# Opening of a streaming-encoder layer: the second narrow slab moved ahead of three query slabs, squares kept in place

## Chip, cores and metric

One Trainium2 chip; the same program runs on 8 NeuronCores at once. The metric is the device time of the slowest core in microseconds (us). TensorE is PE in the profile, VectorE is DVE, ScalarE is ACT, GpSimd is POOL and SyncE, which issues the large loads, is SP.

## The reference, as far as it matters

One encoder layer on x (512 tokens, 2048 features), float32: RMSNorm and one combined input projection `h @ w_in` whose columns feed four head groups (retention, gated linear attention, stick-breaking attention, gated DeltaNet), an output projection, cross-attention into 256 memory tokens, a squared-ReLU MLP, a final RMSNorm. The change touches only the first step:

```
y = x * rsqrt(mean(x*x, axis=-1) + eps) * gain      # ln_mix
proj = y @ w_in                                     # keys, values, gates: all tokens; queries: own tokens
cos, sin = rotary_tables(positions)
```

## The kernel before, in words

**Layout.** x arrives transposed: `x_all` is 16 feature tiles (KT) of 128 partitions x 512 tokens, loaded in four quarters of four tiles. Each core owns the last 64 of its 512 columns; the other tokens are needed for keys, values and states. The row scale of RMSNorm, `rstd`, is applied after the projection, so products may start before it is known.

**Slabs.** The projection's weights come as slabs of 128 columns (1 MB each), in the order of `STREAM` (`first_stream`, L101). A *narrow* slab n is multiplied with all 512 tokens in three rounded passes (`narrow`, L614; the products L610 to L612): x times gain is split into `act_hi` (ACT, L1186) and `act_lo` (DVE, L1605), the weights into `w_hi` (ACT, `split_hi`, L1134 to L1141) and `w_lo` (DVE, `split_lo`, L1575), one slab ahead. A *query* or *own* slab is multiplied in plain float32 with this core's own columns alone (`whole_product`, L638, L642), 68 columns for a query slab and 64 for an own slab; their input is `own_x` (L1607). The order before is n0, q0, q1, q2, n1, q3, own0, n2, own1, own2, n3, own3, then n4 and so on. n0 is 68 columns wide (gates and decays), its load comes before those of x.

**Loads.** SP issues all slabs in one queue, sorted by `ISSUE` (L201), where a narrow slab counts 2.5 places earlier than it stands. Query and own slabs share two buffers (`own_raw`): a load waits until the product two such slabs before is done (`FREED`, L200, waited for at L504, issued at L506). Narrow slabs have three buffers (`w_raw`).

**Order beside the slabs.** Each engine has a generator `prelude()` with its side work. It hands back SEG where the piece for one slab ends; a HOP is a shorter step. On PE a piece runs after each product up to n3; on DVE and ACT a piece runs once per slab, after that slab's split. `evict(n)` on DVE comes one slab after n's product. Pieces of the prelude, by slab before the change:

- ACT squares the 16 tiles of x into a ring of four (`osq`, `square_x`, L1175 to L1178), three of them between the quarters of x, the rest at n0.
- DVE adds them one by one into `osum` (L1619, L1622), at n0.
- PE, after q2: the ones product of `osum` (L696) for `rstd` and the one of the positions (L698). ACT, at q2: `rstd` (L1150, L1151), then the gates' exponentials.
- DVE, at q2: `evict(0)` (L1583), angles (L1633 to L1637); at n1 sine and cosine arguments; at q3 `delta_conv(0,0)`; at own0 the decays (L1650 to L1657, ending in a scan); at n2 the queries; at own1 `delta_conv(0,1)`.
- PE, after n2: eight transposes of gates and decays (L705), which wait for that scan; after own2 the norm product (L721); at n3 the queries' (L714).

```
ISSUE = sorted(range(1, SLABS), key=lambda w: w - 2.5 if STREAM[w][0] == "narrow" else w)
beside = plan(prelude(), delta, retention, gla, stick)        # slab -> side work, prelude for slabs 0 to 11
FREED[w] = at[i - slots] + 1 if i >= slots else 0
```

Of the kernel before, what the change touches and what calls it, by code (L numbers as in the profile page):

```python
# [9 lines left out]
ALU = mybir.AluOpType  # L10
ACT = mybir.ActivationFunctionType
AX = mybir.AxisListType

P = 128
# [87 lines left out]
def first_stream(narrows, nh):  # L102

    own = [("own", g, j) for g, tiles in GROUP_TILES.items() for j in range(tiles)]
    narrow = [("narrow", n, 0) for n in range(narrows)]
    query = [("query", 0, j) for j in range(nh)]
    stream = [narrow[0], *query[:3], narrow[1], query[3], own[0], narrow[2], *own[1:3], narrow[3], own[3]]
    for n in range(4, narrows):
        stream.append(narrow[n])
        if n < len(own):  # L110
            stream.append(own[n])
    return stream
# [16 lines left out]
def build(nc, x_cols, mem, positions, w_first, gla_w_up, dn_a_log, dn_dt_bias, w_mix_out, w_cross_q, w_key_t, w_value,  # L129
# [53 lines left out]
    GROUPS = list(GROUP_TILES)  # L183
    QUERIES_LAST = STREAM.index(("query", 0, NH - 1))
    GROUP_LAST = {g: STREAM.index(("own", g, GROUP_TILES[g] - 1)) for g in GROUPS}
    LAST_SHARED = max(n for (kind, n, _), after in zip(STREAM, STREAM[1:]) if kind == "narrow" and after[0] == "own") + 1

    O_DNQ, O_DNZ, O_RETQ, O_RETG, O_SBQ, O_GLAG, O_GLAQ = (NH * j for j in range(7))
# [11 lines left out]
            FREED[w] = at[i - slots] + 1 if i >= slots else 0  # L200
    ISSUE = sorted(range(1, SLABS), key=lambda w: w - 2.5 if STREAM[w][0] == "narrow" else w)  # L201
    BEFORE = S - T
    UPS = DFF // D

    MIX, QUERY, KEY = 0, 1, 2
# [46 lines left out]
    with ExitStack() as ctx:  # L252
# [53 lines left out]
        with ExitStack() as scope:  # L306
# [32 lines left out]
            nrm = sb("nrm", [P, T])  # L339
            with ExitStack() as opening:  # L340
                sb = alloc(opening)
                osq = sb("osq", [P, 4, S])
                osum = sb("osum", [P, S])
                ang = sb("ang", [P, S])
                turns = sb("turns", [P, S])
                dec_row = sb("dec_row", [P, S])
                dec_tmp = sb("dec_tmp", [P, S])
                pos_row = sb("pos_row", [1, S], I32)
                pos_rowf = sb("pos_rowf", [1, S])
                freq_col = sb("freq_col", [P, 1])  # L350
                lvl_mask = sb("lvl_mask", [P, 7, P])
# [253 lines left out]
        def _(pe):  # L605
# [8 lines left out]
            def narrow(w, n, mixer):  # L614

                pe.wait_ge(on["slab_lo"], n + 1)
                if n > LAST_SHARED:
                    pe.wait_ge(on["slab_out"], n - 1)
                elif n > 1:
                    pe.wait_ge(on["slab_out"], n)  # L620
                if n == LAST_SHARED + 1:
                    pe.wait_ge(on["own_out"], 1 + len(GROUPS))
                size = SMALL if n == 0 else P
                wh = w_hi[:, n % HI1, 0:KT * size].rearrange("p (k n) -> p k n", k=KT)
                wl = lo_slab(n)[:, 0:KT * size].rearrange("p (k n) -> p k n", k=KT)
                running = mixer is not None and w >= PRELUDE
                for k in range(KT):
                    if n == 0:
                        pe.wait_ge(on["act_ready"], k + 1)
                    last = hi_lo(narrow_ps(n)[0:size], wh[:, k], wl[:, k], act_hi[:, k], act_lo[:, k], k == 0, k == KT - 1)  # L630
                    if k == KT - 1:
                        last.then_inc(on["slab_mul"], 1)
                    if running and k >= 3:
                        running = next(mixer) != SEG
                if running or w < PRELUDE:
                    run_segment(mixer)

            def whole_product(w, ps, x):  # L638
# [5 lines left out]

            def query_product(w, j, mixer):
                if j == 0:
                    pe.wait_ge(on["own_x"], 1)
                whole_product(w, query_turned[:, j], lambda k: own_x[:, k])
                run_segment(mixer)

# [39 lines left out]

            def prelude():

                for _ in range(3):
                    yield SEG
                pe.wait_ge(on["o_add"], KT)
                mm(M[0][:], ones[:], osum[:], start=True, stop=True).then_inc(on["opening_pe"], 1)  # L696
                pe.wait_ge(on["opening_dve"], 1)
                mm(M[1][:], ones[0:1, :], pos_rowf[:], start=True, stop=True).then_inc(on["opening_pe"], 1)  # L698
# [430 lines left out]
        def _(act):  # L1129
# [4 lines left out]
            def split_hi(n):  # L1134

                w = NARROW_AT[n]
                act.wait_ge(raw_in[SLOT[w]], 16 * USES[w])
                if n >= HI1:
                    act.wait_ge(on["slab_mul"], NARROW_AT[n - HI1] + 1)
                size = slab_width(n)  # L1140
                fn(w_hi[:, n % HI1, 0:size], raw_slab(n)[:, 0:size], ACT.Copy).then_inc(on["slab_hi"], 1)  # L1141
# [30 lines left out]
            act.dma_start(pos_row[:], positions).then_inc(on["pos_in"], 16)  # L1172
            act.dma_start(freq_col[:], inv_freq).then_inc(on["pos_in"], 16)
            nc.scalar.preload_act_table_set("natural_log_exp_and_others")
            def square_x(k):  # L1175
                if k >= 4:
                    act.wait_ge(on["o_add"], k - 3)
                fn(osq[:, k % 4], x_all[:, k], ACT.Square).then_inc(on["o_sq"], 1)  # L1178

            act.wait_ge(on["special_in"], 16)  # L1180
            act.wait_ge(raw_in[0], 16)
# [1 line left out]
            for q in range(4):  # L1183
                act.wait_ge(x_in[q], 16)
                for k in range(4 * q, 4 * q + 4):
                    fn(act_hi[:, k], x_all[:, k], ACT.Copy, scale=vecs[:, V_MIX + k:V_MIX + k + 1]).then_inc(on["xg_hi"], 1)  # L1186
                if q < 3:
                    square_x(q)

            def prelude():  # L1190
                for k in range(3, KT):
                    square_x(k)
                for _ in range(3):
                    yield SEG
                act.wait_ge(on["consts"], 1)
# [298 lines left out]
            beside = plan(prelude(), delta, retention, gla, stick)  # L1494
            for w in range(SLABS):
                mixer = beside.get(w)
                if STREAM[w][0] == "narrow" and STREAM[w][1] + 1 < len(NARROW):
                    split_hi(STREAM[w][1] + 1)
                if w == SLABS - 1:
                    act.wait_ge(on["heads_done"], H_GLA + NH + 1)  # L1500
                    wide_hi(0)
# [63 lines left out]
        def _(dve):  # L1565
# [37 lines left out]
            for k in range(KT):  # L1603
                dve.wait_ge(on["xg_hi"], k + 1)
                stt(out=act_lo[:, k], in0=x_all[:, k], scalar=vecs[:, V_MIX + k:V_MIX + k + 1], in1=f32(act_hi[:, k]),  # L1605
                    op0=ALU.mult, op1=ALU.subtract).then_inc(on["act_ready"], 1)
            tt(own_x[:], x_all[:, :, S - SPREAD:], vecs[:, V_MIX:V_MIX + KT].unsqueeze(2).broadcast_to([P, KT, SPREAD]),  # L1607
               ALU.mult).then_inc(on["own_x"], 1)

            def prelude():  # L1610
                b, a = slice(BETA, BETA + NH), slice(DECAY, DECAY + NH)
# [1 line left out]
                dve.wait_ge(on["pos_in"], 32)  # L1613
                dve.wait_ge(on["pos_zero"], 1)
                v.tensor_copy(pos_rowf[:], pos_row[:]).then_inc(on["opening_dve"], 1)
                for k in range(KT):
                    dve.wait_ge(on["o_sq"], k + 1)
                    if k == 0:
                        v.tensor_copy(osum[:], osq[:, 0]).then_inc(on["o_add"], 1)  # L1619
                    else:  # L1620
                        dve.wait_ge(on["o_add"], k)
                        tt(osum[:], osum[:], osq[:, k % 4], ALU.add).then_inc(on["o_add"], 1)  # L1622
                for _ in range(3):
                    yield SEG
                    yield HOP
                evict(0)
# [33 lines left out]
                delta_silu(0, 0)  # L1660
                take_queries()
                own_queries()
                yield SEG
                yield HOP
                delta_conv(0, 1)
                yield SEG
                yield HOP
# [459 lines left out]
            for w in range(SLABS + 1):  # L2127
# [5 lines left out]
                if mixer is not None:  # L2133
                    early = next(mixer)
                    assert early == HOP
                if w < SLABS and STREAM[w][0] == "narrow" and STREAM[w][1] + 1 < len(NARROW):
                    split_lo(STREAM[w][1] + 1)
                if w == SLABS - 1:
                    wide_lo(0)
                goes_on = run_hop(mixer)  # L2140
# [113 lines left out]
```

## Time and profile before

| | us |
|---|---|
| runs of the kernel before | 1243.72, 1245.63, 1273.89; median 1245.63 |
| profiled execution, its own time | 1243.23 |
| its span, slowest core (core 5) | 1241.5 |
| spans of the other cores | 1232.8 to 1239.6 |
| core 5, PE busy / DVE / ACT | 1113.8 / 811.0 / 638.1 |

Times in rows count from the first instruction of that core. A span is from the first to the last instruction; 1.7 us of the profiled execution lie around it. All rows are core 5's if nothing else is said.

### The profile page before, as it was taken

What the parts mean: (1) busy time and instruction counts of PE and PEld (TensorE: products, weight loads), DVE (VectorE), ACT (ScalarE), POOL (GpSimd) and SP (SyncE); (2) the same over time, 40 slices, a digit from 0 to 9 for tenths busy, and PEclk for the clock granted to TensorE, in tenths of its full rate; (3) what the DMA queues carried; (4) which work ended last, traced back from release to release, by engine and by line L of the source; (5) the groups of instructions that cost most, each with busy time, mean ns of one, the idle gap of its engine ahead of it and who ended that gap; (6) DMA issues with size and microseconds to landing.
All of it is one profiled execution on the core that took longest, in us unless ns stands there. A gap on an engine that the chain in (4) does not pass through costs nothing.

```text
span 1241.5 us, 15672 instructions; the slowest of 8 cores (1232.8 to 1241.5 us)
## 1 busy us (share of the span) xinstructions
PE 1113.8 (90%) x6574; PEld 880.6 (71%) x6574; DVE 811.0 (65%) x853; ACT 638.1 (51%) x657; POOL 39.1 (3%) x118
## 2 busy tenths in 40 slices
PE   5899999999999999999879899998998787867776
PEld 3788788888888888888656788676666555544444
DVE  4685546364533354423788775897998787777777
ACT  5532222223112332234777875786877666666665
POOL 6000000000001200000000000000000000000000
PEclk9799999999999999899889999989988999999999
DMA  8454233232342145117899993999999999999995
GB/s 258 170 161 149 99 136 105 100 136 72 133 137 100 70 136 170 68 68 253 286 343 333 346 352 104 314 346 346 332 346 341 335 345 337 338 343 341 335 345 179
DMA packets 45240, 285.83 MB, mean 230 GB/s; under 512 B 8929, under 2 KB 8945, under 8 KB 11122
## 3 DMA queue, kind: packets, MB, share of 16 engines
q1 hardware_dynamic: 42496, 282.17, 66.1%
q10 hardware_dynamic: 2674, 2.67, 0.7%
q8 instruction: 52, 0.85, 0.3%
q14 instruction: 18, 0.15, 0.0%
HBM read 284.29 MB, written 0.52 MB: 229 GB/s over the span
## 4 chain that ended last, share of the span: by engine, by line
PE 57%; DMA 21%; DVE 15%; ACT 5%; issue 1%; SPq 1%; DVEq 0%; POOLq 0%; ACTq 0%
DMA ring_raw<-in_w_mlp_down_dram 16%; DVE ring L1993 11%; PE slab_ps L610 10%; PE slab_ps L612 9%; PE slab_ps L611 9%; PE slab_ps L642 6%; PE mix_ps L1007 4%; DMA ring_raw<-in_w_mlp_up_dram 4%; PE mix_ps L1004 3%; ACT ring_hi L1391 3%; PE slab_ps L1017 2%; PE mix_ps L1017 1%; DMA w_raw<-in_w_first_dram 1%; PE mix_ps L1047 1%; PE slab_ps L1007 1%
## 5 line engine op out<-in xcount | busy, mean ns | idle before, releaser
L1993 DVE TENSOR_TENSOR ring<-ring_raw,ring_hi 128x2048 fp32r<-128x2048 f32 x207 | 466.3, 2288 | 82.0 <-ACT ring_hi L1391 81.7
L1391 ACT ACTIVATE ring_hi<-ring_raw 128x2048 fp32r<-128x2048 f32 (+1 forms) x209 | 394.9, 1908 | 108.2 <-DMA ring_raw<-in_w_mlp_down_dram 63.0
L610 PE MATMUL slab_ps<-act,w_hi 128*128 128x512 f32 (+1 forms) x496 | 213.9, 431 | 13.2 <-DVE act L1605 13.2
L612 PE MATMUL slab_ps<-act,w_lo 128*128 128x512 f32 (+1 forms) x496 | 197.4, 398 | 0.0
L611 PE MATMUL slab_ps<-act,w_hi 128*128 128x512 f32 (+1 forms) x496 | 197.0, 397 | 0.0
L1007 PE MATMUL mix_ps<-ring,st 128*128 128x512 f32 x400 | 127.8, 433 | 10.3 <-DVE ring L1993 9.2
L1004 PE MATMUL mix_ps<-ring_hi,st 128*128 128x512 f32 x400 | 124.5, 425 | 10.0 <-ACT ring_hi L1391 5.1
L610 PEld LDWEIGHTS slab_ps<-act,w_hi 128*128 128x128 f32 (+1 forms) x496 | 94.1, 190 | 35.9 <-issue 18.7
L612 PEld LDWEIGHTS slab_ps<-act,w_lo 128*128 128x128 f32 (+1 forms) x496 | 94.0, 189 | 22.9 <-issue 1.0
L1007 PEld LDWEIGHTS mix_ps<-ring,st 128*128 128x128 f32 x400 | 78.4, 207 | 43.5 <-DVE ring L1993 29.1
L611 PEld LDWEIGHTS slab_ps<-act,w_hi 128*128 128x128 f32 (+1 forms) x496 | 94.5, 190 | 16.5 <-issue 1.7
L1004 PEld LDWEIGHTS mix_ps<-ring_hi,st 128*128 128x128 f32 x400 | 81.9, 207 | 29.5 <-ACT ring_hi L1391 6.6
L1575 DVE TENSOR_TENSOR w_lo<-w_raw,w_hi 128x2048 fp32r<-128x2048 f32 (+1 forms) x31 | 70.1, 2262 | 40.9 <-ACT w_hi L1141 33.2
L642 PEld LDWEIGHTS slab_ps<-own_x,own_raw 128*128 128x128 f32 x704 | 81.1, 192 | 1.1
L642 PE MATMUL slab_ps<-own_x,own_raw 128*128 128x64 f32 x704 | 81.8, 275 | 0.0
L1141 ACT ACTIVATE w_hi<-w_raw 128x2048 fp32r<-128x2048 f32 x30 | 57.3, 1911 | 37.4 <-PE slab_ps L612 33.3
L1007 PE MATMUL slab_ps<-ring,u_st 128*128 128x512 f32 x96 | 35.6, 453 | 34.9 <-DVE ring L1993 34.8
L1585 DVE TENSOR_TENSOR kv<-slab_ps,rstd 128x512 f32<-128x512 f32 x30 | 20.7, 691 | 64.9 <-PE slab_ps L612 64.8
L1007 PEld LDWEIGHTS slab_ps<-ring,u_st 128*128 128x128 f32 x96 | 15.1, 193 | 54.2 <-DVE ring L1993 53.7
L1007 PE MATMUL slab_ps<-ring,st 128*128 128x512 f32 x112 | 41.7, 456 | 12.8 <-DVE ring L1993 11.8
L1004 PE MATMUL slab_ps<-ring_hi,st 128*128 128x512 f32 x112 | 39.7, 438 | 11.1 <-ACT ring_hi L1391 6.3
L1162 ACT ACTIVATE sq<-mix_ps 128x64 f32<-128x64 f32 x16 | 3.6, 226 | 83.2 <-PE mix_ps L829 41.2
(397 smaller groups left out, 1314.3 us busy)
## 6 DMA issues: line engine op xcount, KB each, us to landing
ring_raw<-in_w_mlp_up_dram SPq DMA_DIRECT2D x64, 1024.0 KB, 25.9
ring_raw<-in_w_mlp_down_dram SPq DMA_DIRECT2D x64, 1024.0 KB, 33.5
w_raw<-in_w_first_dram SPq DMA_DIRECT2D x30, 1024.0 KB, 5.6
own_raw<-in_w_first_dram SPq DMA_DIRECT2D x26, 1024.0 KB, 5.6
ring_raw<-in_w_mix_out_dram SPq DMA_DIRECT2D x16, 1024.0 KB, 10.8
ring_raw<-in_w_cross_q_dram SPq DMA_DIRECT2D x16, 1024.0 KB, 14.6
ring_raw<-in_w_key_t_dram SPq DMA_DIRECT2D x16, 1024.0 KB, 13.4
ring_raw<-in_w_value_dram SPq DMA_DIRECT2D x16, 1024.0 KB, 10.0
```

The lines of the kernel that those rows point to most:

```text
L610: mm(ps, wh, xh, start=first, stop=False)
L611: mm(ps, wh, xl, start=False, stop=False)
L612: return mm(ps, wl, xh, start=False, stop=last)
L642: last = mm(ps, own_slab(w)[:, k * P:(k + 1) * P], x(k), start=k == 0, stop=k == KT - 1)
L1004: mm(wide(e, b)[:], stationary(e, i, b), ring_hi[g % HI][:, b * S:(b + 1) * S], start=i == 0, stop=False)
L1007: last = mm(wide(e, b)[:], stationary(e, i, b), ring[g % RING][:, b * S:(b + 1) * S], start=False, stop=i == SIZE[e] - 1)
L1017: last = mm(folded_half(e, h)[:, k % HK], z[:, k // 4, k % 4 * P:(k % 4 + 1) * P], fold_rows[:], start=True, stop=True)
L1141: fn(w_hi[:, n % HI1, 0:size], raw_slab(n)[:, 0:size], ACT.Copy).then_inc(on["slab_hi"], 1)
L1391: fn(ring_hi[g % HI][:, lo:up], ring_raw[g % RING][:, lo:up], ACT.Copy).then_inc(on["wide_hi"], 1)
L1575: tt(lo_slab(n)[:, 0:size], raw_slab(n)[:, 0:size], f32(w_hi[:, n % HI1, 0:size]), ALU.subtract).then_inc(on["slab_lo"], 1)
L1585: tt(kv[:, NARROW[n][1]], narrow_ps(n)[:], rstd[:], ALU.mult).then_inc(on["slab_out"], 1)
L1993: tt(ring[g % RING][:], ring_raw[g % RING][:], f32(ring_hi[g % HI][:]), ALU.subtract).then_inc(on["wide_lo"], 1)
```

## The change

1. The order becomes n0, q0, **n1**, q1, q2, q3, own0, n2, ... . By the same sort key n1's load is issued first, ahead of q0's.
2. The ones product and the position product leave their place after q2 and stand inside n1's product, after its eleventh of 16 weight tiles (`SUM_AT`).
3. ACT squares x in place, four tiles per instruction, after `act_lo` and `own_x` of that quarter are done: the first quarter ahead of n1's split, three behind it. DVE adds whole quarters pairwise in place: three additions of 2048, one of 1024, one of 512 elements.
4. `own_x` is made in four pieces, each behind its quarter's `act_lo`.
5. n2's split moves from n1 to q0 (`SPLIT_BESIDE`). The preludes of PE and DVE lose one SEG ahead of `rstd`'s users, so the transposes stand after own0 instead of n2; DVE's angles stand at n1, the decays at q3, the queries at own0; `delta_conv(0,1)` stays at own1.

```diff
-    stream = [narrow[0], *query[:3], narrow[1], query[3], own[0], narrow[2], *own[1:3], narrow[3], own[3]]
+    stream = [narrow[0], query[0], narrow[1], *query[1:], own[0], narrow[2], *own[1:3], narrow[3], own[3]]
...
+    SPLIT_BESIDE = {w: n + 1 for w, (kind, n, _) in enumerate(STREAM) if kind == "narrow" and n + 1 < len(NARROW)}
+    SPLIT_BESIDE[STREAM.index(("query", 0, 0))] = SPLIT_BESIDE.pop(STREAM.index(("narrow", 1, 0)))
...
+    SUM_AT = 10
...  PE
-                running = mixer is not None and w >= PRELUDE
+                running = mixer is not None and (w >= PRELUDE or n == 1)
...
-                if running or w < PRELUDE:
+                if running or w < PRELUDE and n != 1:
                     run_segment(mixer)
...
-                    pe.wait_ge(on["own_x"], 1)
+                    pe.wait_ge(on["own_x"], 4)
...
-                for _ in range(3):
+                for _ in range(2):
                     yield SEG
-                pe.wait_ge(on["o_add"], KT)
+                for _ in range(SUM_AT - 3):
+                    yield HOP
+                pe.wait_ge(on["o_add"], 5)
                 mm(M[0][:], ones[:], osum[:], start=True, stop=True).then_inc(on["opening_pe"], 1)
...  ACT
-            def square_x(k):
-                if k >= 4:
-                    act.wait_ge(on["o_add"], k - 3)
-                fn(osq[:, k % 4], x_all[:, k], ACT.Square).then_inc(on["o_sq"], 1)
+            def square_x(q):
+                part = x_all[:, 4 * q:4 * q + 4]
+                act.wait_ge(on["act_ready"], 4 * q + 4)
+                act.wait_ge(on["own_x"], q + 1)
+                fn(part, part, ACT.Square).then_inc(on["o_sq"], 1)
...
-                if q < 3:
-                    square_x(q)
+            square_x(0)
...
             def prelude():
-                for k in range(3, KT):
-                    square_x(k)
+                for q in range(1, 4):
+                    square_x(q)
...
-                if STREAM[w][0] == "narrow" and STREAM[w][1] + 1 < len(NARROW):
-                    split_hi(STREAM[w][1] + 1)
+                if w in SPLIT_BESIDE:
+                    split_hi(SPLIT_BESIDE[w])
...  DVE
-            tt(own_x[:], x_all[:, :, S - SPREAD:], vecs[:, V_MIX:V_MIX + KT].unsqueeze(2).broadcast_to([P, KT, SPREAD]),
-               ALU.mult).then_inc(on["own_x"], 1)
+                if k % 4 == 3:
+                    gains = vecs[:, V_MIX + k - 3:V_MIX + k + 1].unsqueeze(2).broadcast_to([P, 4, SPREAD])
+                    tt(own_x[:, k - 3:k + 1], x_all[:, k - 3:k + 1, S - SPREAD:], gains, ALU.mult).then_inc(on["own_x"], 1)
...
-                for k in range(KT):
-                    dve.wait_ge(on["o_sq"], k + 1)
-                    if k == 0:
-                        v.tensor_copy(osum[:], osq[:, 0]).then_inc(on["o_add"], 1)
-                    else:
-                        dve.wait_ge(on["o_add"], k)
-                        tt(osum[:], osum[:], osq[:, k % 4], ALU.add).then_inc(on["o_add"], 1)
-                for _ in range(3):
+                for h in range(2):
+                    dve.wait_ge(on["o_sq"], 2 * h + 2)
+                    tt(squares(8 * h, 4), squares(8 * h, 4), squares(8 * h + 4, 4), ALU.add).then_inc(on["o_add"], 1)
+                dve.wait_ge(on["o_add"], 2)
+                tt(squares(0, 4), squares(0, 4), squares(8, 4), ALU.add).then_inc(on["o_add"], 1)
+                dve.wait_ge(on["o_add"], 3)
+                tt(squares(0, 2), squares(0, 2), squares(2, 2), ALU.add).then_inc(on["o_add"], 1)
+                dve.wait_ge(on["o_add"], 4)
+                tt(osum[:], x_all[:, 0], x_all[:, 1], ALU.add).then_inc(on["o_add"], 1)
+                for _ in range(2):
                     yield SEG
                     yield HOP
                 evict(0)
...
                 own_queries()
-                yield SEG
-                yield HOP
+                for _ in range(2):
+                    yield SEG
+                    yield HOP
                 delta_conv(0, 1)
```

## Rows read from the trace of the kernel before

**Rows 1.** Page, section 2: busy tenths and granted clock in 40 slices.

```profile
PE   5899999999999999999879899998998787867776
PEclk9799999999999999899889999989988999999999
```

**Rows 2.** Busy time by stretch of 100 us: PE, PEld, DVE, ACT, POOL, PEclk, DMA share, GB/s.

```profile
100.00:200.00 100.00, 100.00 (x883) 83.64 (x882) 58.49 (x119) 26.95 (x44) 2.92 (x6) 1.00 0.34 120
400.00:500.00 100.00, 99.70 (x554) 83.86 (x554) 42.69 (x72) 34.39 (x61) 10.13 (x28) 0.98 0.37 128
700.00:800.00 100.00, 97.25 (x566) 83.26 (x566) 74.86 (x70) 71.23 (x79) 0.00 (x0) 0.99 0.77 263
900.00:1000.00 100.00, 84.38 (x347) 63.56 (x346) 83.63 (x52) 69.70 (x48) 0.00 (x0) 0.87 0.99 341
```

**Rows 3.** Timeline of PE, opening: start us, us, instructions, idle before.

```profile
26.81 3.68 PE L642 MATMUL mix_ps<-own_x,own_raw 128*128 128x68 f32 x32
30.94 3.79 PE L642 MATMUL mix_ps<-own_x,own_raw 128*128 128x68 f32 x32 [0.45 <-DMA own_raw<-in_w_first_dram]
37.61 7.10 PE L642 MATMUL mix_ps<-own_x,own_raw 128*128 128x68 f32 x32 [2.88 <-DMA own_raw<-in_w_first_dram]
45.34 2.08 PE L696 MATMUL mix_ps<-osum,ones 128*128 128x512 f32 x2 [0.64 <-DVE osum L1622]
47.35 2.07 PE L698 MATMUL mix_ps<-pos_rowf,ones 1*128 1x512 f32 x2
49.35 0.80 PE L610 MATMUL slab_ps<-act,w_hi 128*128 128x512 f32 x1
...
62.01 3.68 PE L642 MATMUL mix_ps<-own_x,own_raw 128*128 128x68 f32 x32
80.17 0.42 PE L705 MATMUL mix_ps<-ident,rows 4*128 4x4 f32 x8
87.72 1.08 PE L721 MATMUL mix_ps<-dn_dt,ones 128*128 128x512 f32 x2
```

**Rows 4.** Busy time by stretch in the opening, columns as in rows 2.

```profile
37.60:44.70 7.10, 7.09 (x32) 6.90 (x32) 6.17 (x10) 4.19 (x7) 0.00 (x0) 0.50 0.66 242
49.40:62.00 12.60, 12.60 (x49) 10.27 (x49) 8.19 (x13) 8.73 (x12) 0.00 (x0) 0.86 0.21 88
69.30:80.30 11.00, 11.00 (x52) 8.81 (x52) 10.33 (x18) 1.47 (x2) 0.00 (x0) 1.00 0.67 238
```

**Rows 5.** Timeline of PE on core 0, the third query slab and the ones product.

```profile
35.24 6.02 PE L642 MATMUL mix_ps<-own_x,own_raw 128*128 128x68 f32 x32 [2.20 <-DMA own_raw<-in_w_first_dram]
43.42 2.08 PE L696 MATMUL mix_ps<-osum,ones 128*128 128x512 f32 x2 [2.16 <-DVE osum L1622]
```

**Rows 6.** Timeline of ACT.

```profile
21.80 2.57 ACT L1186 ACTIVATE act<-x_all,vecs 128x512 fp32r<-128x512 f32 x4
28.45 1.91 ACT L1141 ACTIVATE w_hi<-w_raw 128x2048 fp32r<-128x2048 f32 x1 [4.08 <-DMA w_raw<-in_w_first_dram]
```

**Rows 7.** Issues and time to landing: own0 (issued 44.74), n2 (issued 30.89).

```profile
own_raw<-in_w_first_dram SPq DMA_DIRECT2D x1, 1024.0 KB, 5.7
w_raw<-in_w_first_dram SPq DMA_DIRECT2D x1, 1024.0 KB, 10.7
```

**Rows 8.** Timeline of DVE.

```profile
25.25 1.28 DVE L1607 TENSOR_TENSOR own_x<-x_all,vecs 128x1088 f32<-128x1088 f32 x1
33.46 11.83 DVE L1622 TENSOR_TENSOR osum<-osum,osq 128x512 f32<-128x512 f32 x15
48.97 0.69 DVE L1583 TENSOR_TENSOR rows<-slab_ps,rstd 68x512 f32<-68x512 f32 x1 [3.68 <-ACT rstd L1151]
55.90 2.29 DVE L1575 TENSOR_TENSOR w_lo<-w_raw,w_hi 128x2048 fp32r<-128x2048 f32 x1 [1.81 <-ACT w_hi L1141]
62.21 0.69 DVE L1585 TENSOR_TENSOR kv<-slab_ps,rstd 128x512 f32<-128x512 f32 x1 [2.50 <-PE slab_ps L612]
72.20 1.22 DVE L1657 TENSOR_TENSOR_SCAN rows<-turns,dec_tmp 4x512 f32<-4x512 f32 x1
```

More of the change, by code:

```diff
@@ L341, in build @@
                 sb = alloc(opening)
-                osq = sb("osq", [P, 4, S])
+                sb("beside", [P, 4, S])
                 osum = sb("osum", [P, S])
@@ L1186, in _, with prelude @@
                     fn(act_hi[:, k], x_all[:, k], ACT.Copy, scale=vecs[:, V_MIX + k:V_MIX + k + 1]).then_inc(on["xg_hi"], 1)
-                if q < 3:
+            square_x(0)
+            def prelude():
+                for q in range(1, 4):
                     square_x(q)
-            def prelude():
-                for k in range(3, KT):
-                    square_x(k)
                 for _ in range(3):
@@ L1606, in _ @@
                     op0=ALU.mult, op1=ALU.subtract).then_inc(on["act_ready"], 1)
-            tt(own_x[:], x_all[:, :, S - SPREAD:], vecs[:, V_MIX:V_MIX + KT].unsqueeze(2).broadcast_to([P, KT, SPREAD]),
-               ALU.mult).then_inc(on["own_x"], 1)
+                if k % 4 == 3:
+                    gains = vecs[:, V_MIX + k - 3:V_MIX + k + 1].unsqueeze(2).broadcast_to([P, 4, SPREAD])
+                    tt(own_x[:, k - 3:k + 1], x_all[:, k - 3:k + 1, S - SPREAD:], gains, ALU.mult).then_inc(on["own_x"], 1)
+            squares = lambda k, n: x_all[:, k:k + n]
             def prelude():
@@ L2135, in _ @@
                     assert early == HOP
-                if w < SLABS and STREAM[w][0] == "narrow" and STREAM[w][1] + 1 < len(NARROW):
-                    split_lo(STREAM[w][1] + 1)
+                if w in SPLIT_BESIDE:
+                    split_lo(SPLIT_BESIDE[w])
                 if w == SLABS - 1:
```

## The prediction

> **What bounds the kernel now.** I read the page first: PE is the engine that is nearly always busy, and the granted clock dips in the first slices [rows 1]. Then the stretches of 100 us: from 100 to 500 us PE is busy for 100.00 (first of the four) to 99.70 (last) of 100 us and the transfers idle two thirds of the time; late in the run the transfers take 0.99 of the time, but between 700 and 800 us their share falls to 0.77 with PE at 97.25, so they had to wait for PE there [rows 2]. Nothing in between has a start of its own, so I take a shift of PE in the opening as handed on to the end one for one; how far that may fail is a rival. The change is thus read on one quantity: when n2's product ends and the transposes are done, 80.6 us before (80.17 and 0.42) [rows 3]. From there on the order of the work is the same but for these transposes, which stand ahead of n2 afterwards.
>
> The timeline of PE from n0's end shows 53.8 us until then: 26.81 to 80.6. At full clock the work costs: q0, q1, q2, q3, own0 at 3.6 each (3.68 with the last item's tail) = 18.1; n1 and n2 at 11.0 each (48 products in 69.3 to 80.3) = 22.0; ones and position products 0.9 each by L721 (1.08 for two with its tail, 0.9 from start to the next start), 1.8; transposes 0.4. Sum 42.3 [rows 3, 4]. The rest, 11.5 us, is idle time and clock. Idle: 0.45 before q1, 2.88 before q2, 0.64 before the ones product = 4.0 [rows 3]. Clock: after the 2.88 us without work it is at 0.50, and q2 takes 7.10 instead of 3.6, the ones and position products 2.0 each instead of 0.9, and n1, from 49.35 to 62.01, takes 12.7 instead of 11.0: 3.5 + 2.2 + 1.7 = 7.4 [rows 3, 4]. So a wait of under 3 us cost more in clock than in idle time. Two more readings matter. q2 ran 7.10 us on end without lifting the clock, nor did what followed; only n1's dense products did, after some 3.5 us at the low level (0.86 of full speed over 12.6 us is 3.5 us at half) [rows 4]. And while the clock is high, q3 and own0 back to back keep it [rows 3].
>
> **The change, part by part** (core 5, from q0).
>
> *q0's load.* n1's load now goes ahead of q0's. They are equal in size, so q0 lands where n1 landed, 28.45 [rows 6], and PE waits 28.45 - 26.81 = 1.6 us. Bounds: nothing if the loads run earlier, 2.2 us if the landing slips as for core 0's q2 [rows 5]. I take 1.6. Moving n1's split ahead costs nothing on PE: n1 takes q0's place, and q0 had landed before 26.81, since its product began there without a wait.
>
> *Squares, own_x.* x's last quarter is converted from 21.80 to 24.37 [rows 6]. Then the square of four tiles; no row has this form, the nearest is the split of 2048 elements, 1.91 [rows 6]; bounds 0.6 (one tile in the ring's pace) and 2.5 (four single ones). I take 1.9: 26.3. n1's split on ACT to 28.2, on DVE 2.29 [rows 8] to 30.5. That is hidden: q0 runs from 28.45 to 32.1. own_x in pieces ends with the last quarter, near 25.7 instead of 26.5, hidden by q0's wait (before it was 1.28 us in one [rows 8]). Further squares 28.2 to 33.9; DVE adds 2.29 + 2.29 behind the last, 1.2 (by the 1088-element row, 1.28), 0.69 [rows 8], with hand-overs 6.6: osum at 40.5 instead of 45.3. In-place operands could make these dearer or cheaper; bounds 5 and 9 us, which moves osum to 39 to 43.
>
> *Ones and position products inside n1.* They come after 11/16 of 11.0 = 7.6 us of n1. If n1 starts at 32.1 that is 39.7, so PE waits 0.8; if n1 starts later, nothing. They are gone from after q2, and with them its 0.64 wait.
>
> *n2's split beside q0.* n2's load is released by q0's end as before and lands about 10.7 us behind it [rows 7], at 42.8. DVE's split waits for it, and behind that split on DVE stand evict(0), the angles, sine, conv and decays; on ACT rstd. Before, these took from 48.97 to 73.42 (72.20 + 1.22), of which about 6.6 us are the split of n2 and waits (55.90, 62.21) [rows 8]: 17.9 us of work. Split done 4.3 us after landing (1.91 + 2.29 and hand-over): the scan ends at 32.1 + 10.7 + 4.3 + 17.9 = 65.0. New waiter: the transposes now stand after own0, ahead of n2, and behind them on PE is all else. Whether they wait depends on when own0 ends, below.
>
> *Three query slabs in a row.* q1 and q2 have landed when n1 ends. q3 needs q1's buffer, so its load is issued at q1's end; own0 issued 5.7 us before it landed [rows 7], while q2 takes 3.6. PE waits 5.7 - 3.6 = 2.1 us before q3. Before, that stood between q1 and q2 (2.88), and q3 was loaded under n1. own0 is issued at q2's end and is there in time if q3 is slow. Bounds of the wait: none (q1 landed 2.5 us behind n1, 28.45 to 30.94, when loads follow each other) and 3.5 (q2: released at q0's end, 30.5, there at 37.61, 7.1) [rows 3, 6].
>
> *Clock.* The trace has the clock kept over 0.45 us idle and lost over 2.20 and 2.88 us [rows 3, 5]. I expect it lost at the 2.1 us before q3, and then nothing lifts it until n2: q3 takes 6.0 to 7.1 [rows 3, 5], own0 7.1, n2 12.7. For q0's wait of 1.6 us between the two, I go by the nearer row, 2.20: lost on the slower cores, partway in q0.
>
> *Sum, with the clock lost twice.* q0 28.45 + 3.6 + 1.7 (half of it slow) = 33.8; n1 12.7 and the two products 1.8 = 48.3 (osum, 40.5, is early); q1, q2 = 55.5; wait 2.1, 57.6; q3 6.6, own0 7.1 = 71.3; the scan, at 33.8 + 32.9 = 66.7, is hidden by these slow products; transposes 0.5; n2 12.7 = 84.5, against 80.6: +3.9. If the clock holds over q0's wait: 32.1; n1 11.0 + 0.8 + 1.8 = 45.7; 52.9; 55.0; 68.7; 81.9: +1.3. The eight cores share the loads and differ in phase; the slowest decides, so I take +3.9. The profiled execution would take 1243.2 + 3.9 = 1247.1. That execution stood 2.4 below the median of the runs and near the lowest; I put the forecast between, 1248.
>
> The Trainium skill, "DMA: Bandwidth & Descriptors", fits a transfer as about 2.0 us fixed plus its bytes over 436 GB/s, which gives an estimate of 4.4 us for one slab. By that the wait before q3 would be 0.8 us and the first rival below would be likelier; the trace has 5.7 [rows 7] and decides.
>
> **Rivals.**
> 1. *The clock holds* (other side: faster). If q3 lands a microsecond sooner, after 4.7 us, the wait is 1.1 us. Then 45.7 (n1 done), 52.9, wait 1.1, q3 and own0 7.2 = 61.2, and now the scan at 65.0 is the last: the transposes wait 3.8 us, n2 from 65.5, 76.5 at full clock, 78.2 if that wait costs clock: -2.4 to -4.1, time 1241. For it: 0.45 us did not cost clock. Against: 2.20 did [rows 5], and 5.7. It decides below some 1.2 us of wait.
> 2. *The delay is lost on the way* (no change). The late stages are held by transfers [rows 2]; if these start by something other than PE, the opening's shift doesn't reach the end: 1243 to 1246, take 1245. Against it: PE is full from 100 to 500 us, and at 700 to 800 the transfers pause [rows 2].
> 3. *Clock lost inside n1.* If osum comes 2 us or more late (in-place adds at their upper bound, 43), PE idles amid n1, the position product with its single row follows (it lifted nothing before [rows 3, 4]), and q1 and q2 come in at the low clock, 7.1 each: +7.0, less the 2.1 before q3, which then vanishes, on top of +1.3 to +3.9, with 1 to 2 us more of idle: about +8, time 1252.
> 4. *The order doesn't reach the chip as said* is excluded: n1's load is first in the queue by its key.
>
> **How the numbers follow.** Forecast (clock lost once or twice, +1.3 to +5) 0.55, own range 1244 to 1251; rival 1 0.18; rival 2 0.13; rival 3 0.14. 1240 takes in most of rival 1, 1254 most of rival 3. A measurement of this kernel tells about 2% (25 us) from no change; no case reaches that. Faster by over 2% 0.01, within 0.97, slower 0.02.
>
> **What the profile after would show.** Right: q0 waits 1 to 2 us for its load; the ones product stands inside n1 near 40 to 43 us; a wait near 2 us before q3, then the low clock over q3, own0 and n2's first 3.5 us; n2's end at 82 to 85. Wrong: q3 and own0 at 3.6 us each, an idle PE before the transposes, or n2's end below 80; or n2 late and the span unchanged.

## The result and the profile after

The changed kernel took 1251.72 us in the median of 21 runs (lowest 1247.57), the kernel before beside it 1248.22. The ratio is 1.0044, 95% interval 1.0029 to 1.0058: slower by 5.5 us of some 1248, far within 2%. (The medians are over all runs; the ratios here and below leave out those in which one die ran some per cent longer at a lower clock, which either kernel has.) Two later measurements, e9 and e12 below, gave 1.0000 (0.9976 to 1.0024) and 1.0041 (1.0027 to 1.0055). The profiled execution took 1249.42; the eight cores span 1235.0 to 1247.7 us, 1232.8 to 1241.5 before. (The profile of before was quick for its kernel: 1243.23 against 1248.22, so of the 6 us between the two profiles a part is not the change's.)

First the timeline of PE on core 7, the slowest after; columns as in [rows 3]. L645, L701, L703 and L710 are L642, L696, L698 and L705 of before.

```profile
27.16 3.76 PE L645 MATMUL mix_ps<-own_x,own_raw 128*128 128x68 f32 x32 [0.78 <-DMA own_raw<-in_w_first_dram]
39.19 1.12 PE L701 MATMUL mix_ps<-osum,ones 128*128 128x512 f32 x2 [0.72 <-DVE osum L1632]
40.24 1.12 PE L703 MATMUL mix_ps<-pos_rowf,ones 1*128 1x512 f32 x2
44.84 7.25 PE L645 MATMUL mix_ps<-own_x,own_raw 128*128 128x68 f32 x64
53.49 4.90 PE L645 MATMUL mix_ps<-own_x,own_raw 128*128 128x68 f32 x32 [1.39 <-DMA own_raw<-in_w_first_dram]
58.18 7.03 PE L645 MATMUL slab_ps<-own_x,own_raw 128*128 128x64 f32 x32
65.14 0.60 PE L710 MATMUL mix_ps<-ident,rows 4*128 4x4 f32 x8
```

The ones and position products now cost 1.1 each inside n1 instead of 2.1, n1 is done at 44.8, and q1 and q2 take 7.25 together. So far the change does what it says. Then PE waits 1.39 us before q3, and q3 takes 4.90 and own0 7.03 instead of 3.6 each. Core 0 shows the same twice, at q0 too:

```profile
28.48 5.85 PE L645 MATMUL mix_ps<-own_x,own_raw 128*128 128x68 f32 x32 [2.02 <-DMA own_raw<-in_w_first_dram]
48.38 7.25 PE L645 MATMUL mix_ps<-own_x,own_raw 128*128 128x68 f32 x64
58.74 7.09 PE L645 MATMUL mix_ps<-own_x,own_raw 128*128 128x68 f32 x32 [3.10 <-DMA own_raw<-in_w_first_dram]
65.63 7.03 PE L645 MATMUL slab_ps<-own_x,own_raw 128*128 128x64 f32 x32
```

The stretches of core 0, columns as in [rows 2], say why: the granted clock is at its low level (0.50, 1.2 GHz) for part of q0, all of q3, and the first part of n2. (On core 7 it falls partway into q3.)

```profile
28.50:34.40 5.90, 5.90 (x33) 5.90 (x34) 5.32 (x4) 4.96 (x3) 0.00 (x0) 0.61 0.21 83
58.70:65.90 7.20, 7.16 (x34) 7.16 (x34) 6.60 (x8) 2.43 (x4) 0.00 (x0) 0.50 0.66 259
73.00:86.00 13.00, 13.00 (x51) 10.54 (x50) 0.00 (x0) 1.39 (x5) 0.00 (x0) 0.82 0.44 161
```

Before, one such low stretch of 17 us on every core lay over q2, the two small products and the head of n1 [rows 3, 4]. It has moved to q3, own0 and the head of n2: all eight cores lose the clock there, for 13.7 to 20.5 us. VectorE on core 7 answers to [rows 8]:

```profile
29.67 2.27 DVE L1626 TENSOR_TENSOR x_all<-x_all 128x2048 f32<-128x2048 f32 x1
37.18 1.22 DVE L1630 TENSOR_TENSOR x_all<-x_all 128x1024 f32<-128x1024 f32 x1
38.44 0.69 DVE L1632 TENSOR_TENSOR osum<-x_all 128x512 f32<-128x512 f32 x1
59.02 1.22 DVE L1667 TENSOR_TENSOR_SCAN rows<-turns,dec_tmp 4x512 f32<-4x512 f32 x1
78.71 0.69 DVE L1590 TENSOR_TENSOR kv<-slab_ps,rstd 128x512 f32<-128x512 f32 x1 [11.66 <-PE slab_ps L615]
```

osum is ready at 39.1 instead of 45.3, the scan ends at 60.2 instead of 73.4, ahead of the transposes at 65.1. The last line is where n2's result is taken; its start is the mark used from here on (n2's mark). Over the eight cores it has a mean of 79.5 us before and 81.9 after (78.7 to 86.4). From there to 460 us the profile is that of before: 360.00 of 360 us busy on PE in both. The long stage near the transfers' limit moves 338 GB/s before (third line, core 5) and 336 after (second line, core 7). Between the two, single cores lose the clock once more; that is taken up behind the experiments.

```profile
100.00:460.00 360.00, 360.00 (x3026) 300.56 (x3026) 177.67 (x346) 94.73 (x156) 16.73 (x43) 1.00 0.33 114
776.00:1090.00 314.00, 266.26 (x1104) 192.61 (x1103) 264.56 (x143) 225.00 (x151) 0.00 (x0) 0.94 0.99 336
776.00:1090.00 314.00, 270.10 (x1111) 197.83 (x1110) 266.29 (x144) 228.22 (x152) 0.00 (x0) 0.91 0.99 338
```

### The profile page after: what moved, and what is told of

Same layout as the page of the kernel before. It is cut to its first block, busy times and chain, and to the rows that moved or that the text cites. A ratio compares the mean times of both kernels' runs of the same rounds, so it can differ in the third digit from the quotient of the medians.

```text
span 1247.7 us, 15642 instructions; the slowest of 8 cores (1235.0 to 1247.7 us)
## 1 busy us (share of the span) xinstructions
PE 1114.1 (89%) x6574; PEld 880.1 (71%) x6574; DVE 809.2 (65%) x845; ACT 634.7 (51%) x645; POOL 41.6 (3%) x118
## 4 chain that ended last, share of the span: by engine, by line
PE 55%; DMA 22%; DVE 16%; ACT 5%; issue 1%; SPq 0%; DVEq 0%; POOLq 0%; ACTq 0%
DMA ring_raw<-in_w_mlp_down_dram 16%; DVE ring L2004 12%; PE slab_ps L613 9%; PE slab_ps L615 8%; PE slab_ps L614 8%; PE slab_ps L645 7%; DMA ring_raw<-in_w_mlp_up_dram 4%; PE mix_ps L1012 3%; ACT ring_hi L1396 3%; PE mix_ps L1009 2%; PE slab_ps L1022 2%; PE mix_ps L1022 2%; PE slab_ps L1012 1%; PE mix_ps L1052 1%; DMA x_all<-in_x_dram 1%
## 5 line engine op out<-in xcount | busy, mean ns | idle before, releaser
L1009 PE MATMUL mix_ps<-ring_hi,st 128*128 128x512 f32 x400 | 120.7, 414 | 10.4 <-ACT ring_hi L1396 5.5
L1009 PEld LDWEIGHTS mix_ps<-ring_hi,st 128*128 128x128 f32 x400 | 79.2, 201 | 30.2 <-ACT ring_hi L1396 7.1
L645 PEld LDWEIGHTS slab_ps<-own_x,own_raw 128*128 128x128 f32 x704 | 84.6, 198 | 1.7 <-issue 0.5
L645 PE MATMUL slab_ps<-own_x,own_raw 128*128 128x64 f32 x704 | 85.1, 281 | 0.0
```

What stands on the lines that cost most here:

```text
L645: last = mm(ps, own_slab(w)[:, k * P:(k + 1) * P], x(k), start=k == 0, stop=k == KT - 1)
L1009: mm(wide(e, b)[:], stationary(e, i, b), ring_hi[g % HI][:, b * S:(b + 1) * S], start=i == 0, stop=False)
```

## Experiments

All ratios are to the kernel before, run beside on the same chip. Shift of n2's mark: mean over the eight cores of the profiled execution, less 79.5 of before. Shift of spans: mean of the eight cores' spans over the timed runs, less that of before's runs on the same chip. The first four ran on one chip, the next three on a second, the next three on a third; e12 was measured by itself.

| kernel | ratio (95%) | n2's mark | spans |
|---|---|---|---|
| e1: change, busy in q3's wait | 1.0010 (0.9998 to 1.0022) | -2.0 | -0.8 |
| e2: change, q3 loaded early | 0.9987 (0.9974 to 0.9999) | -2.7 | -2.7 |
| e3: change, q0's load first | 1.0039 (1.0027 to 1.0051) | +3.5 | +4.7 |
| e4: before, 3 us more | 1.0039 (1.0027 to 1.0050) | +3.5 | +3.4 |
| e5: before, squares part alone | 0.9975 (0.9956 to 0.9994) | -2.0 | -2.4 |
| e6: q0 and q1 ahead of n1, q3 loaded early | 0.9932 (0.9909 to 0.9955) | -10.3 | -9.4 |
| e7: e2, transposes behind n2 | 0.9925 (0.9901 to 0.9949) | -7.6 | -7.8 |
| e9: change again | 1.0000 (0.9976 to 1.0024) | +2.3 | +2.1 |
| e10: change, transposes behind n2 | 0.9976 (0.9950 to 1.0002) | +1.1 | -0.7 |
| e11: change, busy in both waits | 0.9968 (0.9947 to 0.9989) | -3.8 | -3.8 |
| e12: change, third time | 1.0041 (1.0027 to 1.0055) | +3.9 | +5.2 |

**e1, is it the idle time or the clock?** The wait is left as long as it is, but filled.

```diff
+            def keep_busy(n):
...
+                for _ in range(n):
+                    mm(M[5][:], ones_round[:], act_hi[:, 0], start=True, stop=True)
...  query_product
+                if j == NH - 1:
+                    keep_busy(9)
```

> The changed kernel with nine dense products more (512 columns each, 2.1 us at full clock, written to an unused bank) on PE between q2 and q3, where it waits for q3's load. Theory (the clock lost at that wait is the price): the wait is filled, the clock stays high, q3 and own0 take 3.6 to 3.8 us each instead of 5 to 7.1, n2 starts at full clock; n2's result is taken at 73 to 76 us on the cores that kept the clock over q0's wait, instead of 79 to 86; whole run 5 to 8 us less than the changed kernel, ratio to before 0.997 to 1.000. Rival (the idle time itself is the price): nine products change nothing or add up to 2 us, ratio 1.004 to 1.006.

Core 1, which had kept the clock over q0's wait, and its stretch from q2's end to own0's:

```profile
51.89 2.34 PE L652 MATMUL mix_ps<-act,ones_round 128*128 128x512 f32 x9
54.06 3.68 PE L645 MATMUL mix_ps<-own_x,own_raw 128*128 128x68 f32 x32
57.58 3.73 PE L645 MATMUL slab_ps<-own_x,own_raw 128*128 128x64 f32 x32
61.25 0.42 PE L718 MATMUL mix_ps<-ident,rows 4*128 4x4 f32 x8
```

```profile
51.90:61.60 9.70, 9.70 (x84) 9.22 (x83) 9.18 (x13) 4.17 (x8) 0.00 (x0) 1.00 0.83 300
```

q3 and own0 are back at 3.7 us, the clock at 1.00; n2's mark is at 72.8 on this core against 80.1. On five of eight cores the clock held until n2; on three it was lost one slab later, since own0 now waited 1.0 to 1.5 us for its own load, hidden before by the slow q3. Mean of the mark 77.5, 4.4 less than the change. Useless work that takes as long as the wait made the opening shorter: the clock is the price, not the idle time. (The time alone would not show it: 1.0010 lies below the change's 1.0044 and 1.0041, but not below its 1.0000.) One core also shows that such a wait need not cost: core 4 waited 1.45 us before the transposes and kept the clock.

**e2, take the wait away.**

```diff
+    OWN_AT = [w for w, (kind, _, _) in enumerate(STREAM) if kind != "narrow" and w != QUERIES_LAST]
...
+        own_slab = lambda w: (x_all[:, 8:12].rearrange("p c s -> p (c s)") if w == QUERIES_LAST
+                              else own_raw[:, SLOT[w] - NARROW_RAW])
...
+                if w == QUERIES_LAST:
+                    sp.wait_ge(on["o_add"], 3)
```

> The changed kernel with q3 loaded into space of the squares that is free once they are added (tiles 8 to 11 of x), so it needn't wait for q1's buffer, and own0 takes q1's buffer. Theory: no wait before q3, the clock holds, own0 done near 60 us; then the transposes may wait 0 to 3 us for the scan, n2's result taken at 73 to 77, ratio 0.996 to 1.000. Rival (the scan's chain on VectorE takes the place of the wait and costs the clock as well): the transposes wait over 3 us, n2 starts at the low clock, n2's result near 77 to 79, ratio 1.000 to 1.003.

No core waits before q3. But on seven of eight the transposes now wait, 1.1 to 4.0 us, and the clock falls in that wait or within 1.5 us behind it. The eighth, core 5, waits 0.86 us for own0's load and loses it there. PE of core 2, and the scan that ends the wait:

```profile
56.54 3.76 PE L649 MATMUL slab_ps<-own_x,own_raw 128*128 128x64 f32 x32
64.29 0.60 PE L714 MATMUL mix_ps<-ident,rows 4*128 4x4 f32 x8 [3.99 <-DVE rows L1671]
```

```profile
62.93 1.22 DVE L1671 TENSOR_TENSOR_SCAN rows<-turns,dec_tmp 4x512 f32<-4x512 f32 x1
```

The rival's wait is real, though over 3 us on two cores only; the mean of the mark, 76.9, lies at the late end of the theory's 73 to 77, and the ratio within the theory's range.

**e3, the other order of the first two loads.**

```diff
-    ISSUE = sorted(range(1, SLABS), key=lambda w: w - 2.5 if STREAM[w][0] == "narrow" else w)
+    ISSUE = sorted(range(1, SLABS), key=lambda w: 1.5 if STREAM[w] == ("narrow", 1, 0) else w - 2.5 if STREAM[w][0] == "narrow" else w)
```

> The changed kernel with q0's load issued ahead of n1's, as before. Theory (the order of the loads only moves the wait): q0 starts without a wait, but n1's weights are split 4 to 4.5 us after landing, at 32 to 33 us, so PE waits about 2 us before n1, the squares come later too and the ones product inside n1 waits 2 to 3 us; n2's result within 2 us of the changed kernel's (80 to 85), ratio 1.003 to 1.007. Rival (q0's wait is what costs): n2's result 3 to 4 us sooner, ratio 1.000 to 1.002.

q0 starts at once and n1 waits for its split instead; core 3:

```profile
26.67 3.68 PE L645 MATMUL mix_ps<-own_x,own_raw 128*128 128x68 f32 x32
33.44 0.50 PE L613 MATMUL slab_ps<-act,w_hi 128*128 128x512 f32 x1 [3.09 <-DVE w_lo L1580]
```

All eight cores wait 1.6 to 3.1 us there and all lose the clock (3.4 to 6.9 us of it). The wait moves and, in the mean, nothing is won, as the theory had it; but the ones product waited 0.61 us at most, not 2 to 3. And core 0 shows what else can happen: it waited 1.50 us before q3, kept the clock (q3 3.79, own0 3.76), and its mark stands at 74.6, where the other seven are at 82.6 to 85.6:

```profile
55.14 3.79 PE L645 MATMUL mix_ps<-own_x,own_raw 128*128 128x68 f32 x32 [1.50 <-DMA own_raw<-in_w_first_dram]
59.33 3.76 PE L645 MATMUL slab_ps<-own_x,own_raw 128*128 128x64 f32 x32 [0.41 <-DMA own_raw<-in_w_first_dram]
```

**e4, what is a microsecond in the opening worth?** Thirteen dense products (3.0 us) before q3, in the kernel before.

> The kernel before with thirteen dense products more (3.0 us at full clock, to an unused bank) on PE between n1 and q3: a pure shift of PE in the opening. Theory (a shift is handed on one for one): n2's result and the end 3 us later, ratio 1.002 to 1.003. Rival A (the stage that transfers hold makes more of it): the end 5 to 6 us later, ratio 1.004 to 1.005. Rival B (absorbed): ratio 1.000.

For the 3.0 us put in, the mark moved by 3.5 us, the mean of the spans by 3.4, the slowest core by 0.39%, 4.9 us (3.4 to 6.2). About one for one by the mean of the cores; the slowest core may take more, and rival A is not excluded for it.

**e5, the squares part alone**, with the order of before (the ACT and DVE hunks of the change without `SPLIT_BESIDE` and the SEGs).

> The kernel before with the squares part alone: in place by quarters, added by quarters, own_x in four pieces; order, loads, splits and the place of the ones product as before. Theory (this part is harmless and small): osum is ready 4 to 5 us sooner, near 40 us, so the wait before the ones product (0.6 to 2.2 us, 3.6 to 5.7 where q2 kept the clock) is gone; q2's wait and its clock stay; n2's result 0.5 to 2 us sooner, ratio 0.998 to 1.000. Rival (in-place squares and the later n1 split hurt: the first square stands ahead of n1's split and n1 is split later): ratio 1.001 to 1.003.

Faster by 0.25%, a little beyond the good end of what was expected (0.998); the mark's 2.0 us are at its end. On three cores q2 came without a long wait and the clock held; there the ones product waited for osum (core 5 below) and the loss was only put off:

```profile
34.31 3.79 PE L642 MATMUL mix_ps<-own_x,own_raw 128*128 128x68 f32 x32 [0.40 <-DMA own_raw<-in_w_first_dram]
41.64 1.85 PE L696 MATMUL mix_ps<-osum,ones 128*128 128x512 f32 x2 [3.55 <-DVE osum L1627]
```

So the change's two halves pull apart: squares -0.25%, the rest, by division, some +0.7% (1.0044 / 0.9975; the two were measured apart, so this is rough).

**e6, an order meant to leave no wait for loads**: n0, q0, q1, n1, q2, q3, own0, n2; loads as in e3, q3's as in e2; one SEG more on PE, so that the ones product stays inside n1 and the transposes come behind n2.

```diff
-    stream = [narrow[0], query[0], narrow[1], *query[1:], own[0], ...
+    stream = [narrow[0], *query[:2], narrow[1], *query[2:], own[0], ...
...  prelude of PE
-                for _ in range(2):
+                for _ in range(3):
                     yield SEG
```

> The changed kernel with the order n0, q0, q1, n1, q2, q3, own0, n2; loads of q0, n1, q1 in the order of before; q3 loaded early into the squares' space and own0 into q1's buffer; transposes behind n2 as before. Theory (waits for loads, and the clock they cost, are the whole loss of the opening): no wait over 0.6 us after n0, clock high throughout, n1 near 34.5, n2 near 58, n2's result taken at 69 to 72 us on every core, 8 to 10 us sooner than before, ratio 0.992 to 0.994. Rival A (VectorE's chain is then late: rstd's users end near 64, and n3 or the DeltaNet head waits): PE idles 2 to 5 us between 70 and 105 us, ratio 0.995 to 0.998. Rival B (n1's weights aren't split in time, 33 us, PE waits before n1): one wait of 1 to 3 us, clock lost there for 3.5 to 7 us, ratio 0.994 to 0.997.

Core 5, its timeline and its one stretch from n0's end to n2's:

```profile
26.85 7.41 PE L649 MATMUL mix_ps<-own_x,own_raw 128*128 128x68 f32 x64
41.67 1.02 PE L705 MATMUL mix_ps<-osum,ones 128*128 128x512 f32 x2
47.21 3.68 PE L649 MATMUL mix_ps<-own_x,own_raw 128*128 128x68 f32 x32
50.72 3.74 PE L649 MATMUL mix_ps<-own_x,x_all 128*128 128x68 f32 x32
54.30 3.73 PE L649 MATMUL slab_ps<-own_x,own_raw 128*128 128x64 f32 x32
68.94 0.42 PE L714 MATMUL mix_ps<-ident,rows 4*128 4x4 f32 x8
```

```profile
26.80:70.00 43.20, 43.20 (x275) 37.41 (x275) 37.79 (x46) 22.67 (x26) 0.33 (x1) 1.00 0.61 211
```

PE is busy for all of 43.2 us at full clock. Five cores still wait 0.2 to 0.8 us before q1, where 0.6 at most was expected; seven cores are never at the low level, one is for 10.2 us after a wait of 0.70 us there. (Cores 6 and 7 stand at 0.81 from 66 us on, for 4.7 us.) 0.68% faster than before, by the mark 10.3 us; it beats both kernels. Neither rival shows.

**e7, e2 with the transposes behind n2** (one more SEG before them, one less after).

> The early q3 load (order, loads and all else as changed) with the eight transposes behind n2, as before, instead of behind own0. Theory: the transposes' wait for VectorE's scan (1.5 us seen on one core with q3 loaded early) is the last that the changed order leaves after own0; without it n2 starts right behind own0; n2's result 0 to 2 us sooner than with the early q3 alone (mean 76.9), ratio 0.997 to 0.999. Rival (their place doesn't matter): ratio within 0.001 of the early q3 alone, 0.9987, and the same starts.

0.9925, outside both forecasts on the good side. No core waits after q0 but for 0.6 to 1.2 us before the ones product on five cores, and 0.24 us before own0 on one; the mark falls to 71.9, 5.0 below e2. On cores 0 and 2 the clock was low for 3.4 us inside n1, behind the ones and position products; n1 brought it back. What the early q3 load wins is won only if the scan has time. e6 and e7 can't be told apart by time.

**e8** was to profile the kernel before once more. Four cores of that execution were disturbed (spans of 3105.7 to 5852.9 us), so its time tells nothing. On the other four (spans 1233.9 to 1240.9) the mark is at 78.6 to 80.5, mean 79.6: the base of 79.5 does not rest on one profile alone.

> The kernel before, profiled once more. Theory (the first profile of before was a quick execution: its cores' spans have a mean of 1236.7 us, those of its timed runs one of 1239.1, so 2.4 us of the difference between the two profiles aren't the change's): spans of mean 1238 to 1241, n2's result at 78.5 to 81 on each core as in the first. Rival (its opening varies from run to run as much as the change's does): n2's result spread over more than 3 us among the cores.

**e9 to e11**, on one chip: the change again; the change with the transposes behind n2 and nothing else; the change with `keep_busy(7)` before q0 and `keep_busy(9)` before q3.

> The changed kernel once more, beside the two that follow. Theory: ratio to before 1.003 to 1.006 as measured; on every core a wait of 1.3 us or more before q3 and the low clock for 13 to 21 us behind it; after q0's wait the clock lost on some cores and kept on others (2 of 8 before); n2's result at 78 to 87, mean 81 to 83. Rival (the first profile was a chance): another core mean than 81 to 83.

> The changed kernel with the eight transposes behind n2, as before the change; q3's load late as changed. Theory (the scan is hidden by the slow q3 and own0 as long as q3 waits): no wait at the transposes in the changed kernel to remove, so n2's result within 0.5 us of the changed kernel's and the ratio within 0.001 of it (1.003 to 1.006). Rival (the transposes' place costs in itself, as the early q3 load with and without it, 0.9987 and 0.9925, seems to say): ratio 0.998 to 1.001.

> The changed kernel with dense products in both waits: seven (1.6 us) between n0 and q0, nine (2.1 us) between q2 and q3. Theory (q0's wait costs clock on some cores, by chance): low clock before 40 us on no core, where it was on two to four of eight; q3 and own0 at full clock; then own0 is done near 60 and the transposes wait for the scan, 1 to 3 us; n2's result at 72 to 76 with a spread under 4 us, ratio 0.997 to 1.000, below the 1.001 of the second wait filled alone. Rival (the first wait is harmless): the same as with the second wait filled alone, 1.001 and mean 77.5.

The change again gave the same opening (81.8) and no measurable loss. The lower bounds of waits expected for it were too high: before q3 they went down to 0.71 us and the low clock to 6.8 us. Core 2 kept the clock over 1.17 us before q3 and lost it in own0, behind a second wait of 0.62 us. Cores 6 and 7 stood at 0.81, between the two levels, from 38 to 53 us; in the opening no other core of the three profiles did. In none of its profiles do the transposes wait, so e10 had nothing to remove; its mark lies 1.1 us lower with the clock lost at q0 on three cores, and its ratio, 0.9976, can't be told from e9's (the intervals overlap). That it is lower is left open. In e11 no core is at the low clock before 57 us and the mark is 75.7, 1.8 below e1's, but spread over 7.8 us (72.8 to 80.6) where under 4 were expected; core 6 runs through:

```profile
25.68 1.87 PE L652 MATMUL mix_ps<-act,ones_round 128*128 128x512 f32 x7 [0.67 <-issue]
27.38 3.68 PE L645 MATMUL mix_ps<-own_x,own_raw 128*128 128x68 f32 x32
```

So the first wait costs clock too. The scan held two cores up, by 0.18 and 0.27 us, less than the 1 to 3 expected; own0's load was the next wait, 0.3 to 1.3 us on six cores.

**e12, the change a third time.**

> The changed kernel a third time, since the first two ratios (1.0044 and 1.0000) lie apart though both openings gave n2's result at a mean of 81.8 to 81.9 us. Theory (the opening sets a shift of the eight cores' mean of 2 to 2.5 us; the time of the slowest core scatters round it by 2 us more, with the chip): mean of the cores' spans 2 to 3 us above that of the kernel before on the same chip, ratio between 1.000 and 1.004, n2's result at a mean of 81 to 83. Rival (something after the opening costs 3 us more on some chips): mean of the spans 4 to 6 us above before with the same opening.

1.0041, and a later opening: the clock was lost at q0 on five of eight cores (two in each of the other two profiles), the mark's mean is 83.5. The spans rose by 5.2, 1.3 more than the mark; part of the loss of this chip lies behind the opening. Between 450 and 620 us its cores lose 7.7 us to the clock in the mean, 4.5 in e9 and 3.6 in the profile of before.

## Why the prediction was right, and where not

The direction, the cause and the range held: slower, by a small amount (forecast 1248, range 1240 to 1254, measured 1251.72). That the number came so near is in part luck: another measurement of the same kernel, e9, found no difference, and the core that set the time in the profile, core 7, was not one that lost the clock twice, as the forecast had it for the slowest. By steps:

- *q0's load lands in n1's old place, wait 1.6.* Measured 0.27 to 2.09 on the eight cores, mean 1.5. Right.
- *Squares and additions; osum at 40.5.* One square of 2048 took 1.90 (1.9 taken), the additions 2.27, 1.22 and 0.69 as taken. osum 39.1 on core 7, where x came 0.9 us sooner. Right for the time at which osum is ready. But what an early osum was worth I read off core 5 alone, 0.64 us; the other cores of before waited up to 2.16 [rows 5], and the squares part alone is worth 0.25%.
- *Ones product in n1.* A wait of 0.57 to 0.80 on four cores, none on the others; 0.8 forecast. Right. Rival 3's mechanism, the clock lost inside n1, came on one core of 24 (core 7 of e9, from 41.7, already at 0.81), and on cores 0 and 2 of e7, at waits of 0.61 and 0.98 us, far below the 2 us that the rival asked for.
- *Wait before q3 of 2.1, and the clock with it.* 1.35 to 3.10, mean 1.8; over the three profiles the clock was lost there on 23 of 24 cores, and on the last at own0. q3 took 4.90 to 7.10 and own0 7.0. Shown as the cause by e1 and e2. Right; that it is not certain, core 0 of e3 shows.
- *The scan hidden by the slow q3 and own0.* Right, and the dependence on that cover is shown by e2 against e7. Its size was off: n2's load landed 7.0 us after its issue, not 10.7, so the scan ended at 60.2 where 65.0 was worked out.
- *The clock at q0's wait.* The weak step. I put its loss into the deciding case for the slowest core. It was lost on 2 of 8 cores in the profile, and on 9 of 24 in all three. The two sums themselves stand close to what each kind of core did: where the clock held, +1.3 forecast, the six cores' mean is 80.9, +1.4; where it fell, +3.9 forecast, the two cores are at 83.4 and 86.4, mean +5.4. A mix of both gives the +2.4 of the mark, not the single case. Nor did the slowest core decide by its opening: core 7 kept the clock over q0's wait, its mark was 0.8 us earlier than before, and its span was still the longest.
- *Handed on one for one.* By the mean of the cores, mark and spans agree within 1 us in e2, e4 to e7, e9 and e11, and differ by 1.2 to 1.8 in e1, e3, e10 and e12. The two traces show how far it holds. Taken by the starts of the same VectorE instructions, each core of the change keeps its shift against the same core before within 0.1 us from 132 to 452 us. Behind that the shifts part: by some 620 us core 7 goes from 1.3 us early to 7.6 late, core 5 from 0.3 late to 7.7 early. There some cores lose much more of the clock than others, in both kernels. The stretch from 450 to 620 us, core 5 and core 7 before, then core 7 and core 3 after, columns as in [rows 2]:

```profile
450.00:620.00 170.00, 162.09 (x845) 135.19 (x844) 78.50 (x116) 70.00 (x115) 1.18 (x4) 0.93 0.47 159
450.00:620.00 170.00, 160.57 (x877) 133.07 (x877) 87.66 (x126) 79.03 (x124) 1.17 (x4) 0.99 0.56 175
450.00:620.00 170.00, 161.24 (x844) 134.88 (x843) 79.76 (x116) 70.71 (x113) 1.48 (x4) 0.93 0.48 162
450.00:620.00 170.00, 160.18 (x872) 133.08 (x871) 87.31 (x124) 78.31 (x122) 1.48 (x4) 0.98 0.51 178
```

A mean clock of 0.93 over 170 us is 11.9 us of full clock lost, 0.99 is 1.7. The slowest core of each profile, 5 before and 7 after, is the one that lost most there. So the time of the slowest core carries a loss that the opening does not set, and the ratios of the three measurements, 1.0000, 1.0041 and 1.0044, scatter more than the openings do. Of the 5.5 us of the first one, 2.4 are the mark's. Whether the change has a part in the rest is open: in the mean of the eight cores the clock costs 3.4 to 4.9 us in this stretch in three profiles with the order of before (before, e4, e5), and 4.0 to 7.7 in the ten with n1 moved ahead, and no run tried it apart.
- *Rival 1* (the clock holds, 1241) didn't happen, but its price was right in kind: with the clock held, the scan was the next wait (e2). *Rival 2* (absorbed) is refuted by e4, and by the constant shifts up to 452 us.

The estimate that the prediction took from the Trainium skill, "DMA: Bandwidth & Descriptors", on the anatomy of one DMA, for one slab's load, 4.4 us, rests on a fit to transfers issued by GpSimd; these are issued by SyncE. It has its nearest row after in q3's load on core 7, 4.9 us, and other cores' waits of up to 3.10 us behind a q2 of 3.6 speak of up to 6.7. It comes close where the load is quickest:

```profile
own_raw<-in_w_first_dram SPq DMA_DIRECT2D x1, 1024.0 KB, 4.9
w_raw<-in_w_first_dram SPq DMA_DIRECT2D x1, 1024.0 KB, 7.0
```

(issues at 48.56, q3, and at 31.32, n2.) Even at 4.9 us the wait of 1.39 cost the clock on this core.

## What to carry to other kernels

Price a wait of TensorE by what runs behind it at the low clock, not by its length: from q3's start to n2's mark the eight cores took 25.2 to 28.7 us, where core 1 of e1 took 18.7 at full clock, so 1.4 to 3.1 us of waiting cost 6.5 to 10 us more behind them. Small float32 products with few columns followed, and in none of these traces did they bring the clock back. Put such products where their loads are surely there and let dense ones follow a doubtful wait; count buffers when several small slabs stand in a row. And before moving a product ahead of a consumer, ask what chain on another engine must end first: a place that is free under a slow stretch is not free once the stretch is fast.

## What was not expected of the hardware

All nine losses of the clock at q0's wait came at waits of 1.67 to 2.35 us, but four waits in the same span (1.78, 1.79, 1.81, 2.09) left it high, with the same work around them; nothing in these rows tells the two kinds apart, and what decides is open. Before q3, where the products around the wait are small ones, shorter waits went with the loss: 0.71 us on core 6 of e9, which had stood at 0.81 shortly before, and 0.76 us on core 2 of e11. But 0.79 us on core 4 of e11 and 1.50 us on core 0 of e3 left the clock high, so no length of wait divides them. And filling waits with useless dense products, which costs TensorE time and nothing else, was faster than idling: on one chip 0.9968 against 1.0000 by ratio, whose intervals just overlap, 75.7 against 81.8 us by the mark, and 5.9 us by the mean of the spans.
